# The first token tile runs alone through attention; the rest is spread over its 128 expert gathers, each handled singly

## The chip, the core and the metric

The kernel runs on one core of one Trainium2 chip. A core has a tensor engine (TensorE, PE in the profile), a vector engine (VectorE, DVE), a scalar engine (ScalarE, ACT), a general engine (GpSimd, POOL) and a sync engine (SyncE, SP). Each runs its own instruction stream in order, and they meet only at semaphores. Sixteen DMA engines move data between the chip's memory (HBM) and the core's on-chip memory (SBUF). SyncE issues the plain transfers here, and GpSimd the indirect ones (gathers, which read one table row for each partition).

The metric is device time in microseconds (us) for one execution. The kernel before takes 1670.44 us (median of 3 runs, 1669.96 to 1670.49). The profiled execution took 1669.32 us, with a span of 1667.5 us from its first to its last instruction.

## The reference, cut to what matters

One encoder layer over 512 tokens of width 1024, all in 32-bit floats:

```python
h = rmsnorm(x, g_pre_mix) * (1.0 + sc1) + sh1
y = token_mixer(h, ...)          # 4 heads of softmax attention, 4 heads of gated linear attention, w_out
x = x + gt1 * rmsnorm(y, g_post_mix)
h = rmsnorm(x, g_pre_ffn) * (1.0 + sc2) + sh2
y = peer(h, ...)
x = x + gt2 * rmsnorm(y, g_post_ffn)

def peer(h):                      # for a block of 128 tokens xb
    qry = (xb @ w_peer_q).reshape(P, 8, 256)
    s1, s2 = first half against sub_keys_1, second half against sub_keys_2      # 128 scores each
    # top 16 of each, the 256 sums, top 16 of those -> eidx; gates = softmax(top_s)
    u = expert_u[eidx]                                   # one row of 1024 for each of 8 x 16 experts
    a = einsum('phkd,pd->phk', u, xb)
    w = gates * gelu(a)
    return einsum('phk,phkd->pd', w, expert_v[eidx])
```

The softmax attention of a query tile needs the keys and values of all 512 tokens, but not the other query tiles. The gated linear attention runs over the tokens in both directions. Each token picks 128 experts (8 heads by 16) out of 16384. An expert's two rows, u and v, lie side by side in one table, so one gather fetches one expert for each of 128 tokens: 128 rows of 8 KB, 1.05 MB. There are 512 gathers: 4 token tiles, 8 heads each (32 units), 16 experts a unit.

## The kernel before, in words

The kernel is written by hand, one instruction stream for each engine in program order, and that order alone decides what waits behind what. Tokens are cut into 4 tiles of 128. It has two stages.

**Token mixing.** The modulation vectors, the norm, the input projection and the up-projection of queries, keys and values come first. The up-projection is 16 units `u`. Units 6 and 7 are the rotary swap. Attention follows as 16 units (4 heads by 4 query tiles): scores (L896, L897), row maximum (L1311), exponential on ScalarE (L616), normalising (L1317), transposing (L928), values (L905, one head at a time over all 512 queries). The states of the linear attention (L944, L1355, L1358), its chunk scores (L958) and their masking (L1342) follow. Then four modulation vectors are spread over the partitions: VectorE builds diagonals (`on_diagonals`, L1329), and TensorE multiplies them by ones (L983). Then come `gla_output` (L989 to L1001), the output projection `project_out` (L1036), the two norms (`norm_y`, L1387 to L1392; `norm_x`, L1396 to L1399), and the transposing of the result (`transpose_h2`, L1049).

**Experts.** For each unit `n` TensorE makes the scores against the keys (`unit_scores`, L1093), VectorE finds the 16 experts in 13 stages (`topk_stage`, L1419 to L1461), small matmuls spread indices and gates (L1100), and VectorE takes them (L1465, L1477). GpSimd then issues the unit's 16 gathers (L495) into a ring of slots of 1.05 MB each. A gather that has landed is handled so: VectorE multiplies its u rows with the tokens and sums (`dot`, L1488). ScalarE takes the gelu, the gate, and scales a diagonal (`pair`, L702, L707, L715). TensorE adds the weighted v rows into the sums (`expert_pair`, L1124). Only then is the slot free, and GpSimd may issue the next gather into it. ScalarE and TensorE handle two gathers at a time. TensorE's two gathers of a pair write the lower and the upper 64 partitions of a bank.

The ring has 8 slots at first; a ninth joins at gather 12, a tenth and an eleventh at 144 and 160:

```python
JOINS = (0,) * NB + (12, PH * TOPK + TOPK, PH * TOPK + 2 * TOPK)      # NB = 8
```

The queries of the experts need `w_peer_q`, 16 halves (8 heads by 2) of 512 KB. The first 3 heads are multiplied early, for tile 0 alone (`query_early`, L1064). After that every half is loaded again and multiplied for all tiles, during units 0 to 7 (`query_step`, L1078). SyncE's queue loads them in order (L430), behind the copies that put both 64-token halves of a tile's input beside each other (`copy_rows`, `copy_upper`, L405 to L414).

## Time and profile before

| | before |
|---|---|
| median of 3 runs | 1670.44 us |
| profiled execution, its span | 1669.32 us, 1667.5 us |
| TensorE, VectorE, ScalarE, GpSimd busy | 69%, 69%, 33%, 40% |
| DMA moved | 599.70 MB, of it 545.29 MB on GpSimd's queue |
| first gather issued, last gather issued | 328.64 us, 1636.24 us |

The page of the profile gives each engine's busy share, the span in 40 slices, the DMA queues, the chain of work that ended last, and the costliest groups. A busy share alone says little here: it averages over the mixing stage (up to the first gather at 328.64 us), where TensorE works nearly without a pause, and the gathering stage, where the DMA engines do. Windows of the trace, a timeline of one engine, and the waits of GpSimd show which is which.

### The profile page before, as it was taken

The page shows a single profiled execution, that of the slowest core. Times are in us where ns is not written, and L with a number is a line of the kernel's source. Part 1 is how long each engine was busy: PE and PEld are TensorE (multiplying, and loading weights), DVE is VectorE, ACT ScalarE, POOL GpSimd, SP SyncE. Part 2 cuts the span into 40 slices and gives each one's busy share as a digit, 9 for nine tenths or more (in the row PEclk, how much of TensorE's full clock was granted, in tenths as well). Part 3 has the DMA queues.
Part 4 walks back from the last instruction along what each step waited for, and adds up shares of the span by engine and source line. Part 5 has one row for each costly group of instructions (what it writes and reads, how often), then busy time and mean ns, then how long its engine had stood idle before and what let it go on. Part 6 is the DMA issues. An engine that isn't in the chain of part 4 may idle for free.

```text
span 1667.5 us, 14692 instructions
## 1 busy us (share of the span) xinstructions
PE 1153.3 (69%) x4344; PEld 439.5 (26%) x4344; DVE 1147.5 (69%) x2628; ACT 554.7 (33%) x1682; POOL 661.3 (40%) x578
## 2 busy tenths in 40 slices
PE   6999999976888777656555555555665655565564
PEld 3666356532222222211111111111111111111111
DVE  6897563565766666677777777777777777767754
ACT  4425422241432323333233323332322332323322
POOL 1532300023445344345444454445444434445441
PEclk9999999989999989977777877778677678778777
DMA  8961012389899999999999999999999999999994
GB/s 350 362 218 47 1 51 101 82 315 387 352 426 426 426 426 426 427 427 427 427 427 427 427 427 427 425 426 427 425 420 427 423 426 426 426 426 424 428 419 196
DMA packets 86560, 599.70 MB, mean 360 GB/s; under 512 B 9840, under 2 KB 10096, under 8 KB 17488
## 3 DMA queue, kind: packets, MB, share of 16 engines
q0 software_dynamic: 74880, 545.29, 78.0%
q1 hardware_dynamic: 11600, 53.47, 8.7%
q8 instruction: 34, 0.56, 0.1%
q14 instruction: 46, 0.38, 0.1%
HBM read 593.22 MB, written 2.10 MB: 357 GB/s over the span
## 4 chain that ended last, share of the span: by engine, by line
DMA 41%; PE 29%; DVE 16%; ACT 7%; issue 4%; POOL 3%; DVEq 0%; POOLq 0%; SPq 0%; ACTq 0%
DMA arena<-in_uv,arena 40%; PE ps L1124 15%; DVE arena L1488 6%; POOL arena L495 3%; PE ps L1078 3%; DVE arena L1183 3%; ACT arena L715 3%; PE ps L792 2%; PE ps L1036 2%; ACT arena L707 2%; PE ps L897 1%; ACT arena L702 1%; PE ps L1093 1%; PE ps L905 1%; PE ps L896 1%
## 5 line engine op out<-in xcount | busy, mean ns | idle before, releaser
L1124 PE MATMUL ps<-arena 128*64 128x512 f32 x2048 | 681.4, 802 | 474.3 <-ACT arena L715 474.1
L495 POOL DMA_INDIRECT arena<-in_uv,arena x512 | 594.4, 1161 | 856.8 <-PE ps L1124 618.6
L1488 DVE CUSTOM_DVE_ANT_0 arena<-arena 128x1024 f32<-128x1024 f32 x512 | 625.8, 1226 | 236.8 <-DMA arena<-in_uv,arena 229.6
L1124 PEld LDWEIGHTS ps<-arena 128*64 128x64 f32 x2048 | 153.6, 168 | 899.2 <-ACT arena L715 675.4
L702 ACT ACTIVATE arena<-arena 128x2 f32<-128x2 f32 x256 | 52.1, 203 | 865.0 <-DVE arena L1488 864.8
L715 ACT ACTIVATE arena<-arena 128x64 f32<-128x64 f32 x512 | 150.3, 340 | 0.6 <-ACT arena L707 0.4
L707 ACT ACTIVATE arena<-arena 128x1 f32<-128x1 f32 x512 | 123.0, 287 | 10.6 <-ACT arena L702 0.4
L1078 PE MATMUL ps<-arena 128*128 128x512 f32 (+1 forms) x256 | 118.0, 589 | 0.0
L1183 DVE CUSTOM_DVE_ANT_0 arena<-arena 128x1024 f32<-128x1024 f32 x48 | 66.8, 1446 | 2.1 <-DMA arena<-in_ada 1.9
L1078 PEld LDWEIGHTS ps<-arena 128*128 128x128 f32 x256 | 45.9, 198 | 73.0 <-issue 67.0
L453 POOL TENSOR_TENSOR wlo<-arena,whi 128x1024 fp32r<-128x1024 f32 x14 | 36.3, 2594 | 58.5 <-ACT whi L543 58.3
L1465 DVE CAST arena<-ps 128x16 uint32<-128x16 f32 x32 | 5.6, 174 | 77.2 <-PE ps L1100 77.2
L1036 PE MATMUL ps<-arena 128*128 128x512 f32 x128 | 55.9, 593 | 0.0
L695 ACT ACT_TABLE_LOAD x32 | 41.1, 1283 | 26.6 <-DVE arena L1461 26.1
L1100 PEld LDWEIGHTS ps<-arena 128*64 128x64 f32 x512 | 32.0, 171 | 57.5 <-issue 54.6
L702 ACT ACT_TABLE_LOAD x36 | 46.2, 1283 | 1.1 <-DVE arena L1488 0.3
L1488 DVE DVE_READ_ACCUMULATOR2_ANT arena<- 128x1 f32 x512 | 41.9, 82 | 0.0
L1419 DVE MAX8 arena<-ps 128x8 f32<-128x128 f32 x32 | 9.6, 299 | 44.7 <-PE ps L1093 44.5
L1036 PEld LDWEIGHTS ps<-arena 128*128 128x128 f32 x128 | 23.9, 190 | 28.2 <-issue 28.2
L792 PE MATMUL ps<-arena 128*128 128x512 f32 x64 | 30.1, 625 | 0.0
L1100 PE MATMUL ps<-arena 128*64 128x8 f32 x512 | 27.4, 214 | 1.4 <-DVE arena L1477 1.4
L1311 DVE TENSOR_REDUCE arena<-ps 128x1 f32<-128x512 f32 x16 | 11.1, 692 | 23.7 <-PE ps L897 23.7
(220 smaller groups left out, 1179.1 us busy)
## 6 DMA issues: line engine op xcount, KB each, us to landing
arena<-in_ada SPq DMA_DIRECT2D x16, 1024.0 KB, 6.1
arena<-in_wpq SPq DMA_DIRECT2D x22, 512.0 KB, 7.8
arena<-in_win SPq DMA_DIRECT2D x18, 512.0 KB, 7.4
arena<-in_ada POOLq DMA_DIRECT2D x8, 1024.0 KB, 9.3
arena<-in_uv,arena POOLq DMA_INDIRECT x512, 18.3
arena<-in_wout SPq DMA_DIRECT2D x1, 4096.0 KB, 12.0
arena<-arena SPq DMA_DIRECT2D x13, 256.0 KB, 4.5
arena<-in_x SPq DMA_DIRECT2D x4, 512.0 KB, 7.4
```

The costliest lines, as they stand in the source:

```text
L495: g.indirect_dma_start(ring[slot], None, uv_d, bass.IndirectOffsetOnAxis(ap=eidx[:, n % 4, c, j:j + 1], axis=0),).then_inc(rows_in[slot], 16)
L695: tell(a.activation(etop[:, n % 4], tops[:, n % 4], ACT.Exp, bias=nmx[:, n % 4:n % 4 + 1], accum_out=tsum[:, n % 4:n % 4 + 1]), topk_exp)
L702: tell(a.activation(agelu[:, n % 4, j], adot[:, n % 4, j], ACT.Gelu), gelu_done)
L707: tell(a.activation(wexp[:, n % 4, j, c:c + 1], agelu[:, n % 4, j, c:c + 1], ACT.Copy, scale=gates[:, n % 4, j, c:c + 1]), weight_done)
L715: tell(a.activation(dg[:, 2 * (p % 2) + c], fold, ACT.Copy, scale=wexp[:, n % 4, j, c:c + 1]), diag_ready)
L792: last = mm(ps[:, i], w[:, k % 2, i * P:(i + 1) * P], h1T[:, k], start=(k == 0), stop=(k == KD - 1), skip_group_check=True)
L1036: last = mm(ps[:, b0 + half], mixT[:, k, t * P:(t + 1) * P], wout[:, k, half * 512:(half + 1) * 512], start=(k == 0), stop=(k == KD - 1))
L1078: last = mm(ps[:, 4 + half, c0:], wq_half[half][:, k], h2T[:, k, c0:], start=(k == 0), stop=(k == KD - 1), skip_group_check=True)
L1100: last = mm(ps[kk * HALF:(kk + 1) * HALF, 7, c0 + c * PAIRS:c0 + (c + 1) * PAIRS], ident[:, c * HALF:(c + 1) * HALF], table[:, kk * PAIRS: ...
L1124: last = mm(ps[c * HALF:(c + 1) * HALF, 2 * (t % 2) + half], dg[:, 2 * (p % 2) + c], rows[:, D + half * 512:D + (half + 1) * 512], start=( ...
L1183: tell(v.tensor_tensor_reduce(out=ada[:, n % 4, j], in0=ada[:, n % 4, j], in1=cact, scale=1.0, scalar=0.0, op0=ALU.mult, op1=ALU.add, accu ...
L1488: v.tensor_tensor_reduce(out=rows, in0=rows, in1=twice[t][:, c], scale=1.0, scalar=0.0, op0=ALU.mult, op1=ALU.add, accum_out=adot[:, n % 4 ...
```

## The change

Only the first tile's attention (heads 0 to 3 of query tile 0) is computed ahead of the experts; the linear attention is still computed for all tiles. Tile 0 alone is projected, normed and given its queries, and its gathers start. What is left of tiles 1 to 3 is cut into small steps, and hung on tile 0's 128 gathers by their number `m`, in a function `token_mixing(m)` on each of TensorE, ScalarE and VectorE:

- attention units 4 and 5 stand ahead of the gathers; units 6 to 15 in five bursts of two units, each spread over 10 gathers (`m` = 0 to 49);
- the 16 matmuls of each `project_out(t)` one a gather, from `m` = 12, 38 and 54; the norms 18 and 21 gathers, the transposing 23 gathers after each start;
- the queries of tile 0 for heads 3 to 7 as two small matmuls a gather in the second half of units 0 to 4; the queries of tiles 1 to 3 one matmul a gather (384 columns) from `m` = 82. So every half of `w_peer_q` is loaded twice: 32 loads in place of 22.

ScalarE and TensorE take one gather at a time: `weigh` and `expert` in place of `pair` and `expert_pair`. One gather's two matmuls now write the lower and the upper 64 partitions with the two halves of its features, where they were the two gathers of a pair before. The sums of squares at a tile's end are then added across partitions by one more small matmul (`sum_squares`), and the residual rows are moved into that layout by 16 small copies (`move_x`). Tiles 1 to 3 of x are read from HBM again (`reload_x`). The modulation vectors are spread in the middle of the up-projection, at unit 6. The ring has 7 slots until gather 100, where two join; one more joins at 144, and the eleventh at 224.

```diff
-O_SLOTS = [((O_H1T, O_LAT, O_LAT + 4 * D, O_ADA + 4 * D)[b // 2]) + (b % 2) * 2 * D for b in range(NB)]
-O_SLOTS += [O_BC, SBUF_WORDS - 2 * D, O_GL]
-JOINS = (0,) * NB + (12, PH * TOPK + TOPK, PH * TOPK + 2 * TOPK)
+O_SLOTS = [O_H1T, O_H1T + 2 * D, O_LAT, O_QG, O_R, O_VG, O_X + D, O_BC, O_DECAYED, O_ADA + 4096, O_PERM - 1216]
+JOINS = (0,) * 7 + (100, 100, PH * TOPK + TOPK, 14 * TOPK)
+BURSTS = 6
+OUT_FROM = {1: 12, 2: 38, 3: 54}
+QUERIES_FROM = 82
+        def burst_step(m):
+            return (m // 10 + 1, m % 10) if m < 10 * (BURSTS - 1) else (BURSTS, 0)
...
 # GpSimd, a gather
-                        pool.wait_ge(pairs_summed, before // 2 + 1)
+                        pool.wait_ge(rows_summed, before + 1)
...
 # ScalarE, a gather
+            def weigh(n, g):
+                m, j, c = n * GATHERS + g, g // 2, g % 2
+                act.wait_ge(dots_done, m + 1)
+                tell(a.activation(agelu[:, n % 4, j, c:c + 1], adot[:, n % 4, j, c:c + 1], ACT.Gelu), gelu_done)
...
+                tell(a.activation(dg[:, m % 4], fold, ACT.Copy, scale=wexp[:, n % 4, j, c:c + 1]), diag_ready)
...
+                    if step == 3:
+                        softmax(n)
+                        softmax(n + 1)
+                    elif step == 6:
+                        copy_probT(n)
...
 # TensorE, after up-projection unit 5, and a gather
+                if u == 6:
+                    pe.wait_ge(vg_evac, NT)
+                    for w in range(8):
+                        pe.wait_ge(diag_cols, w + 1)
...
+            def expert(n, g):
+                m, t, c = n * GATHERS + g, n // PH, g % 2
+                pe.wait_ge(diag_ready, m + 1)
...
+                for half in range(2):
+                    last = mm(ps[half * HALF:(half + 1) * HALF, 2 * (t % 2) + c], dg[:, m % 4],
+                              rows[:, D + half * 512:D + (half + 1) * 512], ...)
+                last.then_inc(rows_summed, 1)
...
+            def token_mixing(m):
+                b, step = burst_step(m)
+                n = 4 + 2 * b
+                if b < BURSTS:
+                    if step == 0:
+                        scores(n)
+                    elif step == 1:
+                        rope_scores(n)
+                    elif step == 5:
+                        turn_probs(n)
+                    elif step == 6:
+                        turn_probs(n + 1)
+                    elif step == 7:
+                        values(n)
+                    elif step == 8:
+                        values(n + 1)
+                for t in range(1, NT):
+                    if 0 <= m - OUT_FROM[t] < 2 * KD:
+                        project_out(t, m - OUT_FROM[t])
...
 # VectorE, a gather
+            def token_mixing(m):
+                b, step = burst_step(m)
+                n = 4 + 2 * b
+                if b < BURSTS:
+                    if step == 2:
+                        row_max(n)
+                        row_max(n + 1)
+                    elif step == 4:
+                        normalise_probs(n)
+                        normalise_probs(n + 1)
```

How the order moves, first on VectorE at tile 0's first unit. Before, from the last top-k stage on (L1457 to L1461 end it, L1465 takes the indices that let the gathers start, L1387 to L1392 are tile 2's first norm):

```order
L1457 TENSOR_REDUCE arena<-arena 128x32
L1459 SCALAR_TENSOR_TENSOR arena<-arena 128x16
L1461 TENSOR_SCALAR arena<-arena 128x1
L1465 CAST arena<-ps 128x16
L1387 RECIPROCAL arena<-arena 128x1
L1388 SCALAR_TENSOR_TENSOR arena<-ps,arena 128x1024
L1392 TENSOR_TENSOR arena<-arena 128x1024
```

In the change (L1598 to L1602 end the stages, L1459 and L1460 normalise attention units 4 and 5, L1606 takes the indices, L1612 to L1618 the gates, L1560 and L1561 open unit 1's top-k):

```order
L1598 TENSOR_REDUCE arena<-arena 128x32
L1600 SCALAR_TENSOR_TENSOR arena<-arena 128x16
L1602 TENSOR_SCALAR arena<-arena 128x1
L1459 RECIPROCAL arena<-arena 128x1
L1460 TENSOR_SCALAR arena<-arena 128x512
L1606 CAST arena<-ps 128x16
L1459 RECIPROCAL arena<-arena 128x1
L1460 TENSOR_SCALAR arena<-arena 128x512
L1612 RECIPROCAL arena<-arena 128x1
L1614 TENSOR_SCALAR arena<-arena 128x16
L1618 COPY arena<-ps 128x2x8
L1560 MAX arena<-ps 128x8
```

The tile norms are gone from this place, and one small pair of attention steps stands ahead of the indices. Next TensorE among the gathers. Before, in unit 1 (L1124 is a pair of gathers, L1078 a query matmul, L1093 and L1100 a unit's scores and spreading):

```order
L1124 MATMUL ps<-arena 64x512 x4
L1078 MATMUL ps<-arena 128x512 x2
L1124 MATMUL ps<-arena 64x512 x4
L1093 MATMUL ps<-arena 128x128 x2
L1078 MATMUL ps<-arena 128x512 x2
L1124 MATMUL ps<-arena 64x512 x4
```

In the change, gathers 9 to 13 (L1215 is one gather, L1149 the queries of tile 0, L992 and L998 the scores of a burst, L1123 the output projection of tile 1):

```order
L1215 MATMUL ps<-arena 64x512 x2
L1149 MATMUL ps<-arena 128x128 x2
L1215 MATMUL ps<-arena 64x512 x2
L1149 MATMUL ps<-arena 128x128 x2
L992 MATMUL ps<-arena 128x512 x2
L1215 MATMUL ps<-arena 64x512 x2
L1149 MATMUL ps<-arena 128x128 x2
L998 MATMUL ps<-arena 128x512 x2
L1215 MATMUL ps<-arena 64x512 x2
L1149 MATMUL ps<-arena 128x128 x2
L1123 MATMUL ps<-arena 128x512
L1215 MATMUL ps<-arena 64x512 x2
```

TensorE now changes between 64-wide and 128-wide matmuls at every gather, where it did so at every second, and up to three kinds of other work stand between two gathers.

## Rows read from the trace of the kernel before

**Rows 1.** Windows: us, busy (x count) by engine, PEclk, DMA share, GB/s.

```profile
328.60:443.00 114.40, 86.75 (x332) 36.59 (x331) 72.59 (x183) 40.32 (x113) 41.83 (x36) 0.90 0.88 335
...
443.00:1643.00 1200.00, 756.66 (x2685) 223.41 (x2685) 845.52 (x2064) 384.58 (x1338) 552.59 (x477) 0.80 1.01 426
```

**Rows 2.** Timeline of GpSimd: start, us, operation, idle before and its releaser.

```profile
328.64 1.01 POOL L495 DMA_INDIRECT arena<-in_uv,arena  x1 [142.65 <-DVE arena L1465]
...
420.76 0.94 POOL L495 DMA_INDIRECT arena<-in_uv,arena  x1 [18.49 <-PE ps L1124]
```

**Rows 3.** Timeline of TensorE, 150 to 400 us.

```profile
159.26 2.04 PE L874 MATMUL ps<-arena 128*128 128x512 f32 x4
...
177.35 1.13 PE L896 MATMUL ps<-arena 128*128 128x512 f32 x2 [0.69 <-ACT arena L606]
...
240.55 3.23 PE L944 MATMUL ps<-arena 128*64 128x128 f32 x56
...
248.09 7.31 PE L983 MATMUL ps<-arena 128*128 128x512 f32 x16 [2.44 <-DVE arena L1358]
255.24 0.39 PE L989 MATMUL ps<-arena 128*128 128x128 f32 x2
...
275.72 20.76 PE L1036 MATMUL ps<-arena 128*128 128x512 f32 x48
...
304.07 1.04 PE L1049 MATMUL ps<-arena 128*128 128x128 f32 x8
306.94 5.47 PE L1064 MATMUL ps<-arena 128*128 128x128 f32 x32 [1.83 <-ACT arena L677]
312.77 0.71 PE L1093 MATMUL ps<-arena 128*128 128x128 f32 x4 [0.37 <-ACT arena L684]
...
332.61 3.74 PE L1064 MATMUL ps<-arena 128*128 128x128 f32 x32
```

**Rows 4.** Timeline of VectorE, 160 to 330 us.

```profile
162.48 0.69 DVE L1283 TENSOR_TENSOR arena<-arena 128x512 f32<-128x512 f32 x1
...
231.07 2.49 DVE L1329 TENSOR_TENSOR arena<-arena 128x512 f32<-128x512 f32 x4
...
233.92 2.26 DVE L1358 SCALAR_TENSOR_TENSOR arena<-arena,ps 128x128 f32<-128x128 f32 x6
...
239.94 2.85 DVE L1342 TENSOR_TENSOR arena<-ps,arena 64x512 f32<-64x512 f32 x4 [1.12 <-PE ps L958]
...
316.96 0.30 DVE L1419 MAX8 arena<-ps 128x8 f32<-128x128 f32 x1
...
327.60 0.17 DVE L1465 CAST arena<-ps 128x16 uint32<-128x16 f32 x1 [0.51 <-PE ps L1100]
```

**Rows 5.** The page's DMA issues: KB each, median us to landing.

```profile
arena<-in_wpq SPq DMA_DIRECT2D x22, 512.0 KB, 7.8
...
arena<-arena SPq DMA_DIRECT2D x13, 256.0 KB, 4.5
```

**Rows 6.** Windows again, three short ones and the query steps' stretch.

```profile
353.00:358.00 5.00, 0.49 (x10) 0.46 (x12) 4.38 (x12) 4.38 (x10) 0.00 (x0) 0.76 0.91 220
403.00:413.00 10.00, 10.00 (x25) 4.50 (x24) 0.00 (x0) 0.00 (x0) 0.00 (x0) 1.00 1.01 425
418.00:423.00 5.00, 5.00 (x14) 1.27 (x12) 1.37 (x4) 4.01 (x9) 1.87 (x2) 0.76 0.13 24
443.00:700.00 257.00, 201.56 (x717) 68.37 (x717) 176.32 (x438) 81.55 (x285) 112.61 (x100) 0.93 1.01 426
```

**Rows 7.** The gathers (L495), whole span: issue to landing.

```profile
DMA to landing us min/median/max: 5.3/18.3/21.9
```

**Rows 8.** The chain that ended last, 438 to 452 us, and TensorE's run of query steps.

```profile
442.05 1.91 PE ps L1078 x4
443.97 1.87 PE ps L1124 x8
...
399.75 14.10 PE L1078 MATMUL ps<-arena 128*128 128x512 f32 x32
```

More of the change, by code:

```diff
@@ new lines, in move_x @@
+            def move_x(t):
+                if t:
+                    sp.wait_ge(moved, 64 * t)
+                else:
+                    sp.wait_ge(h2_ready, NT)
+                    sp.wait_ge(h2T_done, NT)
+                    sp.wait_ge(copied[3], 64)
+                for half in range(2):
+                    for c in range(2):
+                        sp.dma_start(xs[t][half * HALF:(half + 1) * HALF, c],
+                                     resid[t][c * HALF:(c + 1) * HALF,
+                                              half * 512:(half + 1) * 512]).then_inc(moved, 16)
@@ new lines, in _ @@
+            load_query(4)
+            load_query(5)
+            copy_beside(0)
+            sp.wait_ge(query_done, 1)
+            reload_x(1)
+            for i in range(6, 14):
+                load_query(i)
+                if i == 13:
+                    sp.wait_ge(o_done, 16)
+                    reload_x(2)
+                    reload_x(3)
+                    copy_away(1)
+            load_query(14)
+            load_query(15)
+            copy_beside(2)
+            load_query(16)
+            load_query(17)
@@ L1068, in query_step, with query_tile0 @@
-            def query_step(i, k):
-                half = i % 2
-                c0 = P if i // 2 + EARLY >= PH else 0
+            def query_tile0(h, i):
+                half, k = i // KD, i % KD
+                if i == 0:
+                    pe.wait_ge(h2T_evac, 2)
+                    if h == 0:
+                        pe.wait_ge(state_ready, 4)
+                    else:
+                        pe.wait_ge(topk_step, (h - 1) * LINKS + 6)
+                    if h < 2:
+                        pe.wait_ge(first_in[h], 32)
+                if k == 0 and h >= 2:
+                    pe.wait_ge(wq_in[half], 16 * (h - 1))
+                w = wq_first[h][half] if h < 2 else wq_half[half]
+                last = mm(ps[:, 6, (2 + half) * P:(3 + half) * P], w[:, k], h2T[:, k, 0:P],
+                          start=(k == 0), stop=(k == KD - 1), skip_group_check=True)
+                if k == KD - 1:
+                    last.then_inc(query_done, 1)
@@ L1130, in _ @@
-            project_out(0)
-            project_out(1, [(transpose_mix, 2), (transpose_mix, 3)])
+            def expert(n, g):
+                m, t, c = n * GATHERS + g, n // PH, g % 2
+                pe.wait_ge(diag_ready, m + 1)
+                if g == 0 and n % PH == 0:
+                    if t == 0:
+                        pe.wait_ge(mixT_evac, NT)
+                    elif t == 1:
+                        pe.wait_ge(h2T_evac, 2 * NT)
+                    else:
+                        pe.wait_ge(sums_taken, t - 1)
+                rows = ring[home[m][0]]
+                for half in range(2):
+                    last = mm(ps[half * HALF:(half + 1) * HALF, 2 * (t % 2) + c], dg[:, m % 4],
+                              rows[:, D + half * 512:D + (half + 1) * 512],
+                              start=(n % PH == 0 and g < 2), stop=(n % PH == PH - 1 and g >= GATHERS - 2),
+                              skip_group_check=True)
+                last.then_inc(rows_summed, 1)
@@ L1297, in _ @@
             dve.wait_ge(proj_act, IN_TILES)
+            for u in range(4):
+                on_diagonals(u)
             decayed_queries(0)
@@ L1335, in mask_scores @@
+            copy_keys(0)
+            copy_keys(1)
+            normalise_probs(0)
+            normalise_probs(1)
+            copy_keys(2)
+            normalise_probs(2)
+            copy_keys(3)
+            normalise_probs(3)
             def mask_scores(d):
@@ L1507, in _ @@
+            mix_heads(0)
+            mix_heads(1)
+            dve.wait_ge(bc_evac, 8)
+            row_max(4)
+            row_max(5)
+            link(v.tensor_tensor(fold, ident[:, 0:HALF], ident[:, HALF:P], ALU.add))
+            link(v.tensor_copy(both[:, 1], fold), fold_ready)
+            norm_y(0)
+            mix_heads(2)
+            norm_x(0)
+            mix_heads(3)
             for k in range(STAGES):
                 topk_stage(0, k)
+            normalise_probs(4)
             take_idx(0)
-            norm_y(2)
+            normalise_probs(5)
```

757 lines of the change are left out of this document (380 added, 377 removed).

## The prediction, made before the changed kernel was run

> **What bounds the kernel now.** I read the windows first, because the page's busy shares mix two stages. From 443 to 1643 us the DMA engines move 426 GB/s at a DMA share of 1.01, while no compute engine is busy for more than 845.52 of the 1200 us [rows 1]. The gathering stage is bound by bytes. The reader should then look at where that state begins. GpSimd issues the first gather at 328.64, after 142.65 us of waiting for the indices [rows 2]. From 328.6 to 443 the DMA moved only 335 GB/s [rows 1]: that is 114.4 x (1 - 335/426) = 24.4 us of DMA time not used. So the kernel is three terms: the time to the first gather, all bytes after it at 426 GB/s, and what the DMA misses until it is saturated. The end (last landing, dot, sum, norm, store) is the same kind of work after as before, and I leave it unchanged. One gather is 1.05 MB / 426 = 2.46 us.
>
> **Term 1: the first gather comes earlier.** I walk TensorE's timeline [rows 3] and replace what the change replaces.
>
> *To the first score.* Before, the rotary swap starts at 159.26 and the first score at 177.35. Now eight spreading matmuls (7.31 us) stand ahead of the swap, and the last four wait for diagonals that VectorE builds (2.49 us for four, [rows 4]) behind its running sums. These end at 162.48 + 0.69 = 163.2 [rows 4], two sets of diagonals move that to 168.2, and the last spreading matmul takes 0.9. The swap starts at 169.1, 9.8 later. ScalarE and VectorE catch up some 1.4 of it, so the first score is at 177.35 + 8.4 = 185.7. The same 7.31 us are gone from 248.09.
>
> *To the first linear-attention output.* Before, 255.24 - 177.35 = 77.9 us. Now the path is: scores of 4 units, 8 matmuls at 1.05 (two records 1.13 with their fill) 8.4; maxima, copies and normalising on VectorE until the last unit is ready 6.4; its transposing and one set of chunk states (half of 3.23) 2.1; values of 4 units, 16 matmuls of 128 columns at 3.74/16, 3.7; chunk states 1.6; then VectorE alone: states 2.6, mask 2.85, states 2.6, mask 2.85 [rows 4]. The sum is 33.1 us, so the first output starts at 218.8.
>
> *To the first gather.* The outputs take 4.9 us a tile ((275.72 - 255.24 less two transposings) / 4), a projection matmul 20.76/24 = 0.87. Tiles 0 and 1: 9.8. Norm and copy until the mixed tile 0 can be projected: 2.4. Sixteen projection matmuls and a transposing: 14.5. That is 245.5. From there to the transposing of the normed tile took 14.5 before (16 matmuls after 275.72 is 289.6, and the row is 304.07). Now the outputs of tiles 2 and 3 and their norms lie in it, 14.4. From the transposing to the gather took 328.64 - 304.07 = 24.6. It loses the 3.5 us in which the scores were ready (312.77 + 0.71) and VectorE, at a tile norm, began the top-k only at 316.96, and 1.7 us of a slow first query product (5.47 against 3.74), and gains 0.65 for normalising one unit: 20.0. Result 245.5 + 14.4 + 20.0 = 279.9; I use 279.5. **Term 1 is -49.1 us**, bounds -55 and -42: every wait I placed on VectorE could be off by a microsecond or two.
>
> **Term 2: more bytes after the first gather.** Loads of the query weights: before, SyncE issued 6 of its 22 ahead of the gathers, so 16 follow [rows 5]. Now 6 of 32 are ahead and 26 follow: 10 more at 0.52 MB / 426 = 1.23 us, 12.3. Two of the three reloads of x come after the first gather: 2.5. On-chip copies of 256 KB: 8 of the 13 came after the first gather, now 3 + 8, and 16 halves that make 8 more, so 11 more. Their price is not their bytes: in 353 to 358, with four of them and hardly anything else, the DMA was 0.91 busy and moved 220 GB/s [rows 6], so one costs 0.91 x 5 / 4 = 1.1 us of DMA time, not 0.6. That is 12.1. **Term 2 is +26.9 us**, bounds +20 (copies at their bytes) and +32 (the 2 KB pieces of `move_x` dearer still).
>
> **Term 3: what the DMA misses.** Before: 24.4, of it 4.0 is those copies' slowness (8 x 0.5), already priced above; 20.4 us are real gaps. One is plain: GpSimd stood still for 18.49 us [rows 2] while TensorE did 32 records of query steps; the DMA still ran at 425 in 403 to 413 and fell to 24 in 418 to 423 [rows 6]. So nine slots carried about 13 of 18.5 us. That block is cut up by the change, and so is the pile of tile norms ahead of the first dots.
>
> The new risk is the ring of 7 slots until gather 100: one round is 7 x 2.46 = 17.2 us. A gather lands at best 5.3 us after its issue [rows 7], so a slot may be held for 11.9 us. The bare work (dot, gelu, gate, diagonal, two matmuls, issue) is about 4 us when single. Each burst adds one lump: 4 score matmuls (2.1 + 2.1 us) on TensorE. VectorE stands at `row_max` until they are done, with the next dots queued behind it; ScalarE's exponentials with two table loads (about 4 us) follow, VectorE waits for them at `normalise_probs`, and those dots' gelus are queued behind. Adding these up gather by gather, the worst slot of a burst is held 8 to 9 us. That fits.
>
> TensorE's load must fit too. One alternation of a pair with two query matmuls costs 1.87 + 1.91, while 32 records in a row take 14.10, 0.44 each, so 1.75 for four [rows 8]. A change of kind costs 0.16. A single gather is then (1.87 - 0.16)/2 + 0.16 = 1.02, a projection matmul beside it 0.88 + 0.16 = 1.04. Gathers 0 to 69: 70 gathers with the unit's small matmuls at 1.11, 78; five bursts at 7.1 (4.2 scores, 1.0 transposing, 1.9 values), 36; 64 small query matmuls at 0.23, 15; 48 projection matmuls, 50; two transposings, 2. Sum 181 us. The DMA needs 172 for the gathers, 12 for ten weight halves, 2.5 for x and 8 for seven copies: 195. TensorE is 93% full at full clock, and over it in gathers 12 to 27 and 38 to 53 (some 47 against 44 us). I take 3 us for each of these two, 9 us for queue effects, and 2.5 for the first landing: **17.5 us, so term 3 is 17.5 - 20.4 = -2.9**. Bounds: 5 us (all hidden) and 75 (below).
>
> A rule bears on the 0.16: the Trainium skill, TensorEngine Tiling (Array Packing), Key Properties, says that changing the tiling mode drains the engine, while moving between tiles of one mode does not. By that rule single handling doubles the drains; without any such cost TensorE's sum would be 181 - 70 x 0.16 - 48 x 0.16 = 162 us, and the queue effects small. The 1.91 against 1.75 agrees with it.
>
> **Sum.** -49.1 + 26.9 - 2.9 = -25.1 us on a span of 1667.5: 1642.4. The profiled execution took 1.8 us more than its span, and the median of the runs is 1.1 above that: 1642.4 + 1.8 + 1.1 = **1645 us**. From gather 100 on nothing should change, as DMA still sets the pace.
>
> **Rivals.**
> - *A, all hidden.* The ring never runs dry beyond the start, 5 us in place of 17.5: 1633. For it: nine slots bridged 13 us of standstill. Against: TensorE's 93%.
> - *B, TensorE sets the pace for 70 gathers.* Granted clock was 0.93 in 443 to 700, with the same kind of mixture [rows 6]. At 0.93, 181 becomes 195 us, level with the DMA, and two in-order queues that are both full wait for each other: 15 us more, 1660. Against: the engine pauses less now, and without pauses in 403 to 413 the clock was 1.00.
> - *C, slower: the 7-slot ring starves.* Place: the issue of gather m + 7, which waits for gather m's sum. In the bursts three engines wait for each other in turn. If gathers 0 to 99 run at the 335 GB/s that the before kernel reached while it mixed late work with gathers [rows 1], the 117 MB of that stretch take 349 in place of 275 us, 58 more than I allowed: 1703. It decides once the mean of the stretch is under 117/(275 + 17.5 + 25) = 369 GB/s. For it: that row, with more slots. Against: most of that gap was single blocks that the change cuts up.
> - *D, the change doesn't bring the gathers forward.* If another step (output weights, mixing of tiles 2 and 3) held tile 0 until 305, the gain is 24 where I have 49, and the rest costs 24: 1670, a tie. The output weights are asked for at about 212 and have 19 us to land.
>
> **How the numbers follow.** Forecast 0.52, A 0.13, B 0.18, C 0.12, D 0.05. Two runs of this kernel can't be told apart within 0.2%, 3.3 us. Faster: the forecast, A, B, and little else: 0.82. Same: most of D and the edge of B and C, 0.05. Slower: C and a share of D, 0.13. The likeliest case with the bounds of its terms (-7/+7, -7/+5, and -9/+12 of the gaps, not all at one end) is 1632 to 1658. For 8 in 10 I reach into B and the foot of C: 1628 to 1672.
>
> **What would show it.** The first gather's issue near 279.5 (within 7 us), the first output of the linear attention near 219, GB/s in the first 100 gathers near 400, and 426 from there on. Total bytes up by about 10 MB, 32 weight loads. TensorE over 85% busy in the first 190 us of gathers at a clock above 0.93. Term 2 is wrong if the bytes differ; term 3 is wrong if GpSimd waits there for the sums and the rate is well off 400. The forecast as a whole fails if the ring starves, which would show as VectorE idle, released by the gathers, in gathers 10 to 70 while landing takes 5 to 7 us.

## The result, and the profile after

The changed kernel is slower, by less than one per cent. The median of its runs is 1680.31 us (1678.57 to 1682.09, 6 runs), that of the kernel before, beside it on the same chip, 1670.2 us. The ratio is 1.0061, 95% interval 1.0049 to 1.0074: 8 to 12 us. The forecast was 1645 us and faster; the time lies outside the range given.

The profiled execution took 1681.68 us with a span of 1679.9. The page (the gathers' row: busy us, mean ns, idle time before; then DMA issues with KB each and median us to landing):

```profile
L548 POOL DMA_INDIRECT arena<-in_uv,arena x512 | 546.4, 1067 | 902.2 <-PE ps L1215 785.2
...
arena<-in_wpq SPq DMA_DIRECT2D x32, 512.0 KB, 7.5
...
arena<-arena SPq DMA_DIRECT2D x14, 256.0 KB, 13.6
arena<-arena SPq DMA_DIRECT2D x16, 128.0 KB, 12.5
```

The gathers begin earlier, at 285.8 for 328.64 in [rows 2]. Rows of the timelines of GpSimd and TensorE (start, us, operation, idle before and its releaser) answer to [rows 2] and [rows 3]:

```profile
285.75 1.01 POOL L548 DMA_INDIRECT arena<-in_uv,arena  x1 [91.36 <-DVE arena L1606]
...
219.43 0.46 PE L1089 MATMUL ps<-arena 128*128 128x128 f32 x2 [3.01 <-DVE arena L1485]
...
233.46 8.80 PE L1123 MATMUL ps<-arena 128*128 128x512 f32 x16 [2.04 <-ACT arena L710]
...
242.53 7.03 PE L1123 MATMUL ps<-arena 128*128 128x512 f32 x16
...
266.86 5.94 PE L1149 MATMUL ps<-arena 128*128 128x128 f32 x32 [1.17 <-ACT arena L740]
```

What follows is slower. The windows (us, busy and count by engine, PEclk, DMA share, GB/s) answer to [rows 1]; the last one is the whole time from the first gather to the issue of the ninety-seventh:

```profile
286.00:336.00 50.00, 39.09 (x184) 20.33 (x184) 34.35 (x99) 20.11 (x57) 18.13 (x19) 0.77 0.93 364
336.00:386.00 50.00, 41.96 (x167) 16.21 (x167) 33.40 (x85) 24.07 (x63) 14.64 (x15) 0.93 0.91 348
386.00:436.00 50.00, 37.93 (x174) 16.92 (x174) 31.09 (x73) 31.41 (x76) 14.15 (x15) 0.86 0.81 299
436.00:486.00 50.00, 44.68 (x180) 16.78 (x176) 30.96 (x76) 24.56 (x66) 17.16 (x16) 0.97 0.94 331
486.00:564.00 78.00, 62.06 (x244) 23.11 (x244) 56.66 (x126) 39.04 (x104) 27.37 (x26) 0.89 1.01 399
564.00:684.00 120.00, 81.70 (x286) 23.72 (x286) 69.28 (x176) 43.37 (x133) 46.17 (x42) 0.94 1.02 390
684.00:1640.00 956.00, 646.66 (x2158) 158.56 (x2156) 684.24 (x1651) 403.35 (x1262) 407.63 (x381) 0.79 1.01 427
...
285.80:590.00 304.20, 244.46 (x1000) 99.01 (x1000) 199.48 (x494) 148.72 (x392) 100.46 (x97) 0.88 0.94 354
```

There are two kinds of loss here. From 286 to 486 us the DMA share is below 1 and the rate far below 427: the queues are empty at times. From 564 to 684 the share is 1.02 and the rate still only 390: the queues are full, of something that moves slowly. From 684 us on the rate is what it was before.

The spans add up as follows, with the start of the last dot from the timelines of VectorE (1654.47 before, 1665.43 after). The first gather comes 42.8 us earlier. From it to the last dot it was 1654.47 - 328.64 = 1325.8 us, and is 1665.43 - 285.8 = 1379.6, so 53.8 longer, where the forecast had 26.9 - 2.9 = 24.0. From the last dot to the end it is 1.4 longer. That makes +12.4, the difference of the spans.

Who waits in the 200 us in which the queues run empty (the waits from 286 to 486 us: us in total, times, longest):

```profile
POOL arena L548 <- PE ps L1215: 132.0, 55, 7.2
ACT arena L763 <- DVE arena L1629: 60.0, 28, 9.0
PE ps L1215 <- ACT arena L774: 32.3, 13, 4.7
ACT arena L681 <- PE ps L1006: 17.1, 7, 3.9
DVE arena L1606 <- PE ps L1185: 16.9, 3, 7.6
DVE arena L1454 <- PE ps L998: 16.5, 4, 6.8
DVE arena L1560 <- PE ps L1178: 13.4, 4, 3.7
...
DVE arena L1629 <- DMA arena<-in_uv,arena: 1.2, 1, 1.2
```

GpSimd waits for a free buffer, that is for TensorE's `expert` (L1215). TensorE waits for ScalarE's diagonal (L774), ScalarE for VectorE's dot (L1629). VectorE hardly ever waits for a gather to land (1.2 us), but 46.8 us for TensorE: for the spread indices (L1606), the attention scores (L1454) and the unit's scores (L1560). The circle is closed. What it does to a buffer can be worked out. GpSimd issued gather 7 at 301.40 and gather 62 at 483.08, one every 3.30 us, so a round of the seven buffers took 23.1 us. The median landing from 286 to 486 us took 8.0, so a buffer was held for some 15 us behind its landing. The first pair of heads shows it (timeline of all engines; some rows of helpers left out):

```profile
301.05 3.78 PE L992 MATMUL ps<-arena 128*128 128x512 f32 x4
...
307.24 0.69 DVE L1454 TENSOR_REDUCE arena<-ps 128x1 f32<-128x512 f32 x1 [6.84 <-PE ps L998]
...
310.33 0.20 ACT L763 ACTIVATE arena<-arena 128x1 f32<-128x1 f32 x1 [8.98 <-DVE arena L1629]
...
311.26 1.28 ACT L756 ACT_TABLE_LOAD   x1
...
311.30 1.08 PE L1215 MATMUL ps<-arena 128*64 128x512 f32 x4 [3.08 <-ACT arena L774]
...
314.31 1.28 ACT L763 ACT_TABLE_LOAD   x1
...
316.62 1.98 PE L1215 MATMUL ps<-arena 128*64 128x512 f32 x4 [4.25 <-ACT arena L774]
```

VectorE stood 6.84 us before the maximum, with landed gathers behind it. So ScalarE had no dot for 8.98 us, and TensorE no diagonal: 3.08 us before the `expert` at 311.30. The 4.25 us before the next one, at 316.62, have another cause. The dot for it had ended by 311.45, but ScalarE was at the unit's exponential and the burst's two, with a table load before and one behind, until 315.6. So a burst holds the gathers up twice, once at the maximum and once at the exponentials.

### The profile page after: what moved, and what is told of

The parts are those of the page before. It is cut to its first block, busy times and chain, and to the rows that moved or that the text cites. A ratio compares the mean times of both kernels' runs of the same rounds, so it can differ in the third digit from the quotient of the medians.

```text
span 1679.9 us, 15743 instructions
## 1 busy us (share of the span) xinstructions
PE 1217.0 (72%) x4608; PEld 438.6 (26%) x4608; DVE 1155.5 (69%) x2633; ACT 704.3 (42%) x1973; POOL 615.4 (37%) x578
## 4 chain that ended last, share of the span: by engine, by line
DMA 45%; PE 22%; DVE 18%; ACT 11%; issue 3%; POOL 1%; ACTq 0%; DVEq 0%; SPq 0%; POOLq 0%
DMA arena<-in_uv,arena 44%; PE ps L1215 9%; DVE arena L1629 6%; DVE arena L1314 3%; PE ps L1123 2%; ACT L763 2%; ACT arena L774 2%; PE ps L880 2%; ACT arena L767 2%; ACT L756 2%; PE ps L1149 1%; PE ps L1178 1%; ACT arena L763 1%; PE ps L992 1%; PE ps L1014 1%
## 5 line engine op out<-in xcount | busy, mean ns | idle before, releaser
L1215 PE MATMUL ps<-arena 128*64 128x512 f32 x2048 | 702.8, 774 | 408.2 <-ACT arena L774 407.3
L548 POOL DMA_INDIRECT arena<-in_uv,arena x512 | 546.4, 1067 | 902.2 <-PE ps L1215 785.2
L1629 DVE CUSTOM_DVE_ANT_0 arena<-arena 128x1024 f32<-128x1024 f32 x512 | 626.4, 1226 | 248.5 <-DMA arena<-in_uv,arena 240.5
L763 ACT ACTIVATE arena<-arena 128x1 f32<-128x1 f32 x512 | 103.5, 202 | 681.2 <-DVE arena L1629 680.7
L1215 PEld LDWEIGHTS ps<-arena 128*64 128x64 f32 x2048 | 119.0, 159 | 854.2 <-ACT arena L774 818.6
L774 ACT ACTIVATE arena<-arena 128x64 f32<-128x64 f32 x512 | 178.0, 348 | 48.9 <-ACT arena L767 2.2
L767 ACT ACTIVATE arena<-arena 128x1 f32<-128x1 f32 x512 | 150.7, 294 | 18.6
L1163 PE MATMUL ps<-arena 128*128 128x384 f32 x256 | 120.8, 555 | 0.0
L1123 PE MATMUL ps<-arena 128*128 128x512 f32 x128 | 69.3, 643 | 2.0 <-ACT arena L710 2.0
L1560 DVE MAX8 arena<-ps 128x8 f32<-128x128 f32 x32 | 9.6, 299 | 88.7 <-PE ps L1178 88.7
L1163 PEld LDWEIGHTS ps<-arena 128*128 128x128 f32 x256 | 39.6, 195 | 93.7 <-issue 93.5
L1149 PE MATMUL ps<-arena 128*128 128x128 f32 x256 | 47.5, 331 | 4.2 <-issue 3.0
L1149 PEld LDWEIGHTS ps<-arena 128*128 128x128 f32 x256 | 38.5, 226 | 42.9 <-issue 41.4
L1185 PEld LDWEIGHTS ps<-arena 128*64 128x64 f32 x512 | 29.3, 162 | 52.9 <-issue 45.2
L1629 DVE DVE_READ_ACCUMULATOR2_ANT arena<- 128x1 f32 x512 | 42.1, 82 | 0.0
L1178 PEld LDWEIGHTS ps<-arena 128*128 128x128 f32 x128 | 24.9, 274 | 39.0 <-issue 38.3
L1178 PE MATMUL ps<-arena 128*128 128x128 f32 x128 | 33.2, 403 | 0.5 <-ACT arena L746 0.5
L1606 DVE CAST arena<-ps 128x16 uint32<-128x16 f32 x32 | 5.6, 173 | 38.4 <-PE ps L1185 38.4
```

The source lines that it names most:

```text
L548: g.indirect_dma_start(ring[slot], None, uv_d, bass.IndirectOffsetOnAxis(ap=eidx[:, n % 4, c, j:j + 1], axis=0),).then_inc(rows_in[slot], 16)
L763: tell(a.activation(agelu[:, n % 4, j, c:c + 1], adot[:, n % 4, j, c:c + 1], ACT.Gelu), gelu_done)
L767: tell(a.activation(wexp[:, n % 4, j, c:c + 1], agelu[:, n % 4, j, c:c + 1], ACT.Copy, scale=gates[:, n % 4, j, c:c + 1]), weight_done)
L774: tell(a.activation(dg[:, m % 4], fold, ACT.Copy, scale=wexp[:, n % 4, j, c:c + 1]), diag_ready)
L1123: last = mm(ps[:, out_banks(t) + half], mixT[:, k, t * P:(t + 1) * P], wout[:, k, half * 512:(half + 1) * 512], start=(k == 0), stop=(k == ...
L1149: last = mm(ps[:, 6, (2 + half) * P:(3 + half) * P], w[:, k], h2T[:, k, 0:P], start=(k == 0), stop=(k == KD - 1), skip_group_check=True)
```

## The experiments

Two theories, and two terms of the sum. *Meetings*: three in-order engines are made to meet within one or two gathers of each other, and hold each other up. *Ring*: seven buffers until gather 100 are too few (my rival C). The terms: TensorE's load, and the price of bytes and copies. Differences to the changed kernel are worked out from the ratios to the kernel before, as (ratio - 1.0061) x 1670. With the intervals of both they are uncertain by 2.5 to 4 us.

### Two buffers earlier

```
-JOINS = (0,) * 7 + (100, 100, PH * TOPK + TOPK, 14 * TOPK)
+JOINS = (0,) * 7 + (82, 62, PH * TOPK + TOPK, 14 * TOPK)
```

> The changed kernel, with the eighth and ninth buffer of the ring given out from gather 82 and 62 instead of 100. If the ring's seven buffers are what starves the DMA queues after 284 us, the stretch after gather 62 fills sooner, but most of the loss lies before gather 62 (some 43 us of empty time between 284 and 500 us, nearly none of it later), so about 2 us are gained: 1677 to 1680. If buffers were the matter all the way, 5 us or more. If the three engines hold each other up and the buffers only show it, nothing: within 1.5 us of 1680.

Measured: ratio 1.006 (1.0039 to 1.0081), no difference. It settles little, as nothing is changed before gather 62, and the ninth buffer is free only when a copy has landed, GpSimd's gathers leave in order, and GpSimd stood once for it (its waits: us, times):

```profile
  DMA arena<-arena: 10.4, 1
```

### The kernel before, with seven buffers

```
-JOINS = (0,) * NB + (12, ...)
+JOINS = (0,) * 7 + (100, 100, ...)
```

> The kernel before, with its ring held at seven buffers until gather 100 (it has eight from the start and nine from gather 12). This prices seven buffers alone, without attention beside the gathers. If seven buffers starve the queues by themselves, it loses what the changed kernel lost, 20 us or more (1690 and above), and the rate in the 200 us behind the first gather falls towards 340 GB/s. If the changed kernel's loss comes from engines that wait for each other, seven buffers cost this kernel 0 to 6 us (1670 to 1676).

Measured: ratio 1.0079 (1.0062 to 1.0097), 10 to 16 us slower than the kernel before. Neither figure held: more than the 0 to 6 of the one theory, less than the 20 of the other. Its windows answer to [rows 1]:

```profile
328.60:443.00 114.40, 85.15 (x326) 36.48 (x325) 67.64 (x170) 38.89 (x105) 36.67 (x32) 0.88 0.81 302
443.00:643.00 200.00, 154.31 (x539) 51.21 (x537) 131.76 (x328) 63.44 (x217) 87.09 (x78) 0.94 1.01 420
```

The rate falls from 335 to 302 while late work is mixed with the gathers, and recovers to 420 after that. By these rates it lost (335 - 302)/426 x 114.4 = 9 us in the first window and 3 in the second. That fits a ring that is too short where an engine stands still, and almost long enough under even work. The forecast had put nothing down for it. No run gives the changed kernel more than seven buffers before gather 62, so what the short ring costs it there isn't shown.

### The attention's steps apart

```
-            return (m // 10 + 1, m % 10) if m < 10 * (BURSTS - 1) else (BURSTS, 0)
+            return (m // 11 + 1, m % 11) if m < 11 * (BURSTS - 1) else (BURSTS, 0)
-OUT_FROM = {1: 12, 2: 38, 3: 54}
+OUT_FROM = {1: 13, 2: 38, 3: 56}
-                    if step == 2:          # VectorE: row_max
+                    if step == 4:
-                    if step == 3:          # ScalarE: softmax
+                    if step == 4:
-                    elif step == 4:        # VectorE: normalise_probs
+                    if step == 6:
```

and each step after these one gather later (ScalarE's `copy_values` at 10).

> The changed kernel with the attention's steps further apart: a pair of heads takes eleven gathers instead of ten, VectorE's maximum comes three gathers behind TensorE's scores instead of one, and what follows one gather later each. No instruction is added or left out. If the loss is in-order engines meeting too soon, VectorE's wait for the scores (16.5 us in four waits between 286 and 486 us) goes and 8 to 15 us of the run with it: 1665 to 1672. If the ring's size or TensorE's load sets the pace, nothing changes: within 2 us of 1680.

Measured: ratio 0.9976 (0.9964 to 0.9987), some 14 us less than the changed kernel, and a little faster than the kernel before. No work and no byte went; only the places in the queues changed. Both the longer burst and the larger distances can have done it; no run parts them. VectorE's waits from 286 to 486 us and two windows:

```profile
DVE arena L1606 <- PE ps L1185: 16.1, 2, 13.2
DVE arena L1629 <- DMA arena<-in_uv,arena: 11.7, 12, 2.3
DVE arena L1560 <- PE ps L1178: 10.0, 3, 3.9
```

```profile
288.00:338.00 50.00, 41.67 (x216) 23.07 (x216) 39.75 (x113) 24.64 (x67) 22.83 (x22) 0.91 0.98 402
...
388.00:438.00 50.00, 38.49 (x156) 16.45 (x156) 36.39 (x85) 27.82 (x76) 13.15 (x13) 0.83 0.83 305
```

The wait for the scores (L1454) is gone, and VectorE now waits 12 times for a landing, as it should. The rate of the first 50 us is 402 for 364; further on, at 305, it is as bad as it was. And one wait has grown: 13.2 us for the spread indices at once, where the longest had been 7.6.

### The units' meetings apart

```
-                        if g == 0:         # VectorE: take_idx
+                        if g == 3:
-                    if g == 4 and n + 2 < UNITS:   # TensorE: unit_scores
+                    if g == 2 and n + 2 < UNITS:
-                    if g == 1 and 0 < n <= TILE0_QUERIES:   # ScalarE: copy_early
+                    if g == 0 and 0 < n <= TILE0_QUERIES:
```

> The changed kernel with the meetings of each top-k unit further apart: VectorE takes the spread indices behind the fourth dot of a unit instead of the first (16.9 us of waits), and TensorE computes the unit's scores two gathers earlier (13.4 us). If the engines' meetings are the loss, 8 to 15 us are gained: 1665 to 1672; if ring or load, within 2 us of 1680, or a little slower, as the indices come later.

Measured: ratio 1.0049 (1.0032 to 1.0065), 2 us less, which can't be told from nothing. 30 us of VectorE's waits stood at these two places, and moving them brought nothing. The waits from 286 to 486 us say where they went:

```profile
DVE arena L1454 <- PE ps L998: 25.4, 5, 6.8
DVE arena L1612 <- ACT arena L756: 12.0, 4, 4.5
...
DVE arena L1606 <- PE ps L1185: 6.3, 2, 4.1
```

The wait for the unit's scores (L1560) is gone and that for the indices is 6.3 for 16.9 us, but the one for the attention's scores has grown from 16.5 to 25.4, and the one for the gates' exponential (L1612) from 7.1 to 12.0. What was let go at one meeting was for the most part stood at the next. So this run refutes the theory in its simple form, by which each wait costs its own time, and not the theory of a circle.

> The changed kernel with three of the earlier edits together: the attention's steps apart (alone 14 us), the unit's meetings apart (alone 2 us) and the two buffers given out early (alone nothing clear). If the meetings hold one another up, so that each wait let go shows the next, the sum is more than the parts: 1655 to 1662. If only the attention's steps mattered, 1664 to 1668, ratio to the kernel before 0.996 to 0.998.

Measured: ratio 0.9975 (0.9965 to 0.9984), the same as the attention's steps alone. That doesn't show that the units' meetings are worth nothing, as this run also has GpSimd standing twice for the early buffers: 14.0 us before gather 62, for a copy, and 13.1 before gather 82, for VectorE's last tile norm (L1540).

```profile
POOL arena L548 <- DMA arena<-arena: 14.0, 1, 14.0
POOL arena L548 <- DVE arena L1540: 13.1, 1, 13.1
```

### No attention between the gathers

Left out for heads 6 to 15: `scores`, `rope_scores`, `turn_probs`, `row_max`, `softmax`, `normalise_probs`, `copy_probT`; `values` and `copy_values` stay.

> The changed kernel without the attention of heads 6 to 15 between the gathers, but for its last product and copy: no scores, maximum, exponential, normalising or transposes there (the output is not the reference's). It takes about 26 us of TensorE, 15 of VectorE, 23 of ScalarE with its table loads, and all of their meetings, out of the first 50 gathers. If this work beside the gathers is the loss, 15 to 25 us are gained: 1655 to 1665. If ring, loads and copies are, under 5 us: 1675 and above.

Measured: ratio 0.9859 (0.9836 to 0.9881), 34 us less than the changed kernel: more than I expected of the whole theory. The windows show hardly an empty stretch (two of four; the others have 398 and 394 GB/s at a share of 0.96 and 1.01):

```profile
337.00:387.00 50.00, 43.59 (x178) 16.62 (x178) 33.18 (x79) 21.58 (x64) 18.02 (x16) 0.91 1.01 427
387.00:437.00 50.00, 45.13 (x204) 18.22 (x204) 35.82 (x83) 25.87 (x77) 21.23 (x19) 0.92 0.99 405
```

The ring still has seven buffers here, and TensorE is busy for 171 of the 200 us behind 287, against 164 from 286 to 486 in the changed kernel. So neither starves the queues by itself: the attention between the gathers does, with them. This run takes out work, ScalarE's too, together with the meetings, so it doesn't tell which of the two cost what.

### A lighter projection, alone and with the steps apart

```
+                if t and 0 < k < KD - 1:
+                    return
                 last = mm(ps[:, out_banks(t) + half], mixT[:, k, t * P:(t + 1) * P],
```

> The changed kernel with only the first and last of the eight products of each half in the output projection of tiles 1 to 3 (36 of 48 products of 128x512 left out, the output is not the reference's): every wait stays, and TensorE's load in the first 70 gathers falls by 36 x 0.64 = 23 us. If TensorE's load sets the pace, 12 to 20 us are gained: 1660 to 1668. If it is the meetings of the engines, 0 to 8 us: 1672 to 1680.

Measured: ratio 1.0012 (0.9999 to 1.0025), 8 us less: the upper end of what I gave to the meetings. 23 us of TensorE's work with no meeting of their own cost 8.

> The changed kernel with the attention's steps apart (alone -14 us) and the output projection of tiles 1 to 3 cut to two of eight products (alone -8 us; the output is not the reference's). If TensorE's load is a cost of its own beside the meetings, they add: -22, ratio to the kernel before 0.993. If the load cost only through the meetings, no more than 3 us come on top of the 14: 0.996 to 0.998.

Measured: ratio 0.9933 (0.9914 to 0.9952), 21 us less than the changed kernel. 14 and 8 add up. This load of TensorE is a cost beside the meetings, about a third of its time. The window that stayed bad when the steps were set apart stays bad here, 321 GB/s for 305, where without the attention it has 405. What else of the attention holds it there is open.

```profile
388.00:438.00 50.00, 39.21 (x158) 15.73 (x154) 34.13 (x82) 27.90 (x71) 15.18 (x15) 0.86 0.85 321
```

### Shorter weight loads

```
+                if 6 <= i < 16:
+                    sp.dma_start(wq_half[half][:, 0:1, 0:16], wpq_d[h, half][:, 0:1, 0:16])...
```

> The changed kernel with the ten repeated loads of half a megabyte of the query weights (heads 3 to 7 of the first tile) cut to a sliver, the waits kept (the output is not the reference's): 5.2 MB less. If bytes add to the empty time, the 12.3 us that they take at 426 GB/s go: 1668. If they fall in the time in which the queues are starved anyway, they were nearly free: 1675 to 1680.

Measured: ratio 1.0023 (1.0011 to 1.0035), 6 us less, half of the 12.3 priced. That the other half fell in time that the queues had free would explain it; no window parts the two.

### The residual's copies

Left out: `move_x` and the wait for it.

> The changed kernel without the sixteen copies of 128 KB that bring the residual into the gathers' layout between 590 and 665 us (the output is not the reference's), when the queues are full. By their bytes they take 2.1 MB / 426 = 4.9 us, by the rate that fell in those windows about 11: 1675.4 by the one, 1669 by the other.

Measured: ratio 0.9977 (0.9965 to 0.9988), 14 us less. The windows of that stretch, without the copies, and with them in whole rows (next run):

```profile
564.00:684.00 120.00, 91.27 (x316) 26.36 (x312) 80.03 (x200) 46.50 (x148) 49.99 (x47) 0.94 1.01 413
```

```profile
564.00:684.00 120.00, 88.78 (x277) 25.11 (x278) 69.67 (x177) 41.41 (x129) 41.47 (x40) 0.85 1.02 388
```

> The changed kernel with eight copies of 256 KB in whole rows (4 KB per partition) in place of the sixteen of 128 KB in half rows (2 KB); the same bytes, half the packets, the rows land in the wrong layout (the output is not the reference's). If a copy from SBUF to SBUF costs by the packet, half of the 14 us goes: 1673. If it costs by the byte, nothing: within 2 us of 1680.

Measured: ratio 1.0082 (1.0065 to 1.0099). Half as many copies with rows twice as long are not cheaper, so the packet of 2 KB is not likely to be what costs. One thing else changed: all of these rows go to the other 64 partitions, where half of the changed kernel's pieces stay in theirs. If that cost something, it could hide a gain. Next, the copies' work given to TensorE and ScalarE:

```
+            def turn_residual(t, half):
+                ...
+                for c in range(2):
+                    last = mm(ps[half * HALF:(half + 1) * HALF, 2 + c], ident[:, c * HALF:(c + 1) * HALF],
+                              resid[t][:, half * 512:(half + 1) * 512], start=True, stop=True)
+            def take_residual(t):
+                ...
+                tell(a.activation(xs[t], ps[:, 2:4], ACT.Copy), moved)
```

> The changed kernel with the residual brought into the gathers' layout by TensorE (sixteen products with a 64-wide piece of the identity, 128x64x512, and four copies by ScalarE, from gather 92 to 124) in place of the sixteen copies of 128 KB. TensorE has room there. If the copies cost by slowing the gathers' transfers, it gains what leaving them out gained, 10 to 14 us: 1667 to 1671. If TensorE's 9 us of work come back as waits, 1672 to 1678.

Measured: ratio 0.9989 (0.9979 to 0.9999), 12 us less than the changed kernel. Nearly all that leaving the copies out gives is had by doing them on engines with room. The window of the stretch:

```profile
564.00:684.00 120.00, 105.11 (x350) 30.82 (x348) 81.32 (x203) 48.76 (x149) 50.25 (x46) 0.93 1.01 417
```

### Together

Steps apart, units apart, buffers early, residual by TensorE:

> The edits of the two runs before it together: steps apart, buffers early, residual by TensorE. If they add up, 1680 - 16 - 12 = 1652, ratio to the kernel before 0.987 to 0.991. If both recover the same time in the transfer queues, 1660 to 1666.

Measured: 1654.41 us, ratio 0.9907 (0.9889 to 0.9925). They add up. With the ninth buffer at gather 74, so that GpSimd doesn't stand 14 us for the copy:

```
-JOINS = (0,) * 7 + (82, 62, PH * TOPK + TOPK, 14 * TOPK)
+JOINS = (0,) * 7 + (82, 74, PH * TOPK + TOPK, 14 * TOPK)
```

> The kernel with all edits together, with the ninth buffer given out from gather 74 instead of 62. At 62 GpSimd, whose gathers leave in order, stood 14.07 us before it until a copy had landed (460.7 to 475.8 us), with the rate at 305 to 323 GB/s there against 426. If that wait was a cost, 4 to 8 us are gained on the 1654.4: 1647 to 1650, ratio 0.986 to 0.988. If the meetings of the engines hold the gathers back there anyway, under 2 us: 0.990 to 0.992.

Measured: 1651.55 us, ratio 0.9884 (0.9863 to 0.9905), 19 us faster than the kernel before and 30 than the change as made. Whether the 14 us wait cost anything stays open: the gain on the run before, 4 us, is as large as its uncertainty. The other wait is still there, before gather 82, whose buffer is free only when VectorE has ended the last tile norm:

```profile
533.11 1.80 POOL L548 DMA_INDIRECT arena<-in_uv,arena  x1 [13.19 <-DVE arena L1564]
```

No run takes it away. The rate over the stretch of the copies is the full one now:

```profile
564.00:684.00 120.00, 105.59 (x358) 30.34 (x354) 82.08 (x201) 54.04 (x160) 49.51 (x45) 0.97 1.01 426
```

## Why the prediction was wrong

**What bounds the kernel** held: 427 GB/s from 684 us on, and three terms whose sum accounts for the result. On the forecast's scale the first is -42.8. The third is 43 - 20.4 = +22.6 (below). The second, which is what is left of the 53.8 us, is +31.2; it is a remainder and not measured by itself. With 1.4 at the end that is +12.4, where the forecast had -25.1. Of the 37.5 us between them 6.3 lie in term 1, 4.3 in term 2, 25.5 in term 3.

**Term 1** was right in kind and 6.3 us too large: first gather at 285.8 for 279.5, -42.8 for -49.1, within the bounds of -55 and -42. The walk was good to 0.6 us down to the first score (185.47 for 185.7) and the first output (219.43 for 218.8). The error is after that. The outputs of tiles 0 and 1 end at 231.4, so they took 12.0 us where I had 9.8. The walk had priced the sixteen projection matmuls of tile 0 by 20.76/24 of [rows 3], a row at full speed, 13.8. The first half of them takes 8.80 us, the second 7.03; so tile 0 was projected at 249.4 for 245.5. I had also taken 1.7 us off for a slow first query product (5.47 in [rows 3]), and it is slow again, 5.94: the granted clock was 0.54 there, that is mostly its level of 1.2 GHz and not 2.4, after 4.9 us in which TensorE had been busy for 1.08 (windows):

```profile
259.20:264.10 4.90, 1.08 (x10) 0.84 (x9) 3.80 (x6) 1.47 (x3) 0.00 (x0) 1.00 0.00 0
264.10:269.10 5.00, 3.83 (x20) 3.43 (x19) 0.00 (x0) 4.04 (x7) 0.00 (x0) 0.54 0.78 256
```

**Term 2** was right in bytes (+9.24 MB for "about 10", 32 loads) and wrong in two prices that go opposite ways. The ten weight halves cost 6 us and not 12.3, perhaps since half of it fell into empty time. The sixteen small copies, eight times 256 KB, cost 14 us and not 8.8: 1.75 us per 256 KB where I had 1.1. That is 5.2 more, all that my upper bound of +32 left. The 1.1 came from a stretch of [rows 6] in which the copies ran almost alone; beside gathers they were dearer. I had named dearer pieces of 2 KB as a bound, but the run with whole rows speaks against the 2 KB as the reason.

**Term 3 is the step that failed.** I gave the gaps 17.5 us after, 3 less than before. Outside the copies' slowness they were about 43: from 286 to 486 us alone (427 - 335.5)/427 x 200 = 43, with 335.5 the mean of the four windows. What failed in it is the hold of a buffer: I allowed 11.9 us behind the landing, put the worst slot at 8 to 9, and concluded "That fits"; the mean over 55 gathers was some 15. Three parts of it went wrong.
- *The lump of a burst.* I had VectorE standing at `row_max` with the dots behind it, and ScalarE's exponentials behind that, and added up "8 to 9 us" for the worst slot against 11.9 allowed. The chain was right and its size was not: in the first burst VectorE stood 6.84 us, and ScalarE 8.98 behind it. TensorE came to the scores behind a gather, its first two score matmuls took 3.78 us where I had 2.1 (the granted clock was 0.50 from 301 to 305 us, its level of 1.2 GHz, after 5 us in which TensorE had been busy for 2.26), and one more gather stood between them and the rest. I had taken every slot to start with no backlog from the one before; that it did not is argued from the 15 us, and no run shows it by itself. Setting the steps apart gave 14 us back, leaving the work out 34.
- *The load.* 93% full was put down as 6 us. Leaving 23 us of the projection out gave 8. The load itself was under-priced in part: 64 small query matmuls took 24.3 us from 286 to 486, where I had 0.23 each, 15.
- *The ring.* I took it that nine slots had carried 13 of 18.5 us, and charged nothing for having seven. In the kernel before, seven cost 13 us.

The windows for that clock, and the row of the small query matmuls from 286 to 486 us (two records each; busy us, mean ns):

```profile
301.00:305.00 4.00, 4.00 (x8) 1.41 (x8) 0.00 (x0) 0.35 (x1) 0.94 (x1) 0.50 1.03 431
296.00:301.00 5.00, 2.26 (x12) 0.61 (x12) 4.37 (x10) 3.68 (x10) 0.00 (x0) 0.76 1.01 416
...
L1149 PE MATMUL ps<-arena 128*128 128x128 f32 x128 | 24.3, 329 | 0.6 <-issue 0.6
```

The three parts overlap; their sum isn't the loss, and the runs don't give each its own share of the 43. One more part of the change stands untested there: that ScalarE and TensorE take each gather singly. From 684 us on they do so at 427 GB/s, so it costs nothing where nothing else is mixed in; among the attention it may.

**The clock** of 0.93 that I asked for was 0.77 in the first 50 us and 0.86 to 0.97 after. With the steps apart, and fewer pauses of TensorE, the first 50 us had 0.91. My rule on the change of kind, and the 0.16 us for it, was neither confirmed nor refuted: what decided was not the sum of TensorE's times. TensorE was busy for 164 of the 200 us from 286 on, 82%, where I had named over 85% as a sign that the forecast holds. GpSimd's wait for the sums, the sign that term 3 is wrong, did show (132.0 us).

**The rivals.** C came true in its mechanism and its place (GpSimd waiting for the sums, landing in 5 to 9 us), at a smaller size. Its deciding point was a mean of 369 GB/s over the first 100 gathers; the row says 354. On C's own scale, 1670 at 369 and 1703 at 335, that is 1685; it was 1680. I had it at 0.12, because "most of that gap was single blocks that the change cuts up". That was the wrong reading of [rows 1]: the blocks were cut into more and shorter meetings, each of which three engines must keep. But VectorE idle for landed gathers, the sign I gave for the ring's starving, did not show (1.2 us): the sign was wrong too, since the buffers were held by engines, not by transfers. B (TensorE sets the pace) had 15 us more for a load at a clock of 0.93. Part of it came: leaving 23 us of load out gave 8. A (all hidden) did not happen: the gaps were 43 us and not 5. D (gathers not brought forward) fell with the first gather at 285.8.

## What to carry to other kernels

When work is interleaved with a pipeline of in-order engines, count the meetings, not only the busy time: place each consumer several items behind its producer, look at what queues behind the one that waits, and look whether a wait that you let go comes back at the next meeting. Price how long a buffer is held over a whole round, backlog included, and not for one slot alone. And copies between partitions through the DMA queues, in a kernel that the queues bound, may be dearer than their bytes; an engine with room can do them.

## What the runs showed of the hardware

- Copies from SBUF to SBUF beside gathers: 2.1 MB took 14 us (uncertain by 2.5 to 4), as long as 6 MB of gathers, and no less in rows of 4 KB than of 2 KB, at a DMA share of 1.02. Why is open. The Trainium skill, DMA: Bandwidth & Descriptors, Where 436 GB/s comes from, puts the limit of such copies at the fabric's 435 GB/s; by that the 2.1 MB would take an estimated 4.8 us. Beside the gathers the runs show nearly three times that, so as a price the limit is too low here, and the measurement decides.
- Moving the same 2.1 MB by sixteen products with a piece of the identity and four copies on ScalarE gave 12 of the 14 us back (the difference is within the uncertainty), in a stretch where TensorE went from 81.70 to 105.11 of 120 us busy.
- A table load on ScalarE took 1.28 us, and the next operation started right behind it (311.26 and 312.56).
